# Handovers between the stages of a two-layer RWKV-7 / HGRN2 mixture-of-experts trunk: credits, store waits, first operands and the head norm's tile 0 moved

## The diff under test

Nothing of what is computed for the output changes. By stage:

- RWKV projection: the first two r tiles' products no longer wait for ScalarE's credit behind the key stores (`rv_act.open` comes first), and the last head sum is issued after r tile 0. The loop of the r products is unrolled. The wait for the value rows' stores moves from this stage's end to the loads in the scan that read them.
- RWKV scan: `ready` is awaited later; the last chunk's new state isn't formed.
- Experts: the clear of the gather buffer for the last expert stage is made one stage earlier.
- HGRN projection: tile 0's first choice is loaded by itself; ScalarE roots the mean by Ln and Exp (one table, loaded ahead) in place of Sqrt and two VectorE steps; the decays' exponentials of span 0 and the operands `q_bd`, `k_bd` of chunk 0 are formed at its end; the store of the last gate tile is awaited in the scan.
- HGRN scan: starts with chunk 0's operands there; loads gate tiles 0 and 1 and the second half of the output weights; makes the head norm of token tile 0 among its last four chunks; the last new state isn't formed.
- Routing of layer 1: its first output product needs only the barrier; the head sum of tile 1 stands between the halves of tile 0's product. The squares go to the buffer that the scaled rows take later.

The diff, cut to the core. RWKV:

```diff
                     sp.wait_ge(v_dve.sem, v_dve.after("copy", tile))
                     sp.dma_start(d.v_rows.rearrange("(i p) e -> p i e", p=P)[:, :, ds(tile * P, P)],
                                  mix[0][:, b, :].rearrange("p (i e) -> p i e", e=P)).then_inc(kept[b], 16)
-            for b in range(2):
-                sp.wait_ge(kept[b], 16 + 16 * KT + 16 * (KT // 2))
...
-            head_sums(KT - 1)
             rv_pe.open(pe)
             v_pe.open(pe)
+            pe.wait_ge(k_dve.sem, k_dve.after("k", KT - 2))
+            pe.wait_ge(mixed, 2 + KT * 5)
+            for tile in range(KT):
+                n = tile % 4
+                if tile == 1:
+                    head_sums(KT - 1)
+                    pe.wait_ge(unit_dve.sem, unit_dve.after("floor", KT - 1))
+                if n % 2 == 0:
+                    pe.wait_ge(ring_in[n // 2], 16 * (tile // 4) + 16 * 3)
+                pe.wait_ge(rv_act.sem, rv_act.after("copy", tile - 2))
+                product(n // 2, n % 2, mix[0], 2 * (n % 2)).then_inc(rv_pe.sem, 1)
             pe.wait_ge(k_dve.sem, k_dve.after("k", KT - 1))
-            pe.wait_ge(unit_dve.sem, unit_dve.after("floor", KT - 1))
-            for m in range(2):
-                pe.wait_ge(mixed, 2 + KT * (5 + m))
-                with pe.Fori(0, KT // 4) as trip:
-                    for n in range(4):
-                        tile = trip * 4 + n
-                        if n % 2 == 0:
-                            pe.wait_ge(ring_in[n // 2], 16 * trip + 16 * (2 * (m + 1) + 1))
-                        pe.wait_ge(rv_act.sem, rv_act.after("copy", tile + m * KT - 2))
-                        product(n // 2, n % 2, mix[m], 2 * (n % 2)).then_inc(rv_pe.sem, 1)
-                        if m == 1:
-                            pe.wait_ge(rv_act.sem, rv_act.after("copy", tile + KT))
-                            pe.wait_ge(v_dve.sem, v_dve.after("copy", tile - 2))
-                            for k in range(TT):
-                                mm = pe.transpose(psum[:, 4 + 2 * (n % 2) + k // 4, (k % 4) * P:(k % 4 + 1) * P],
-                                                  out[n % 2][:, k * P:(k + 1) * P], c.ident[:])
-                            mm.then_inc(v_pe.sem, 1)
+            pe.wait_ge(mixed, 2 + KT * 6)
+            with pe.Fori(0, KT // 4) as trip:
+                for n in range(4):
+                    tile = trip * 4 + n
+                    if n % 2 == 0:
+                        pe.wait_ge(ring_in[n // 2], 16 * trip + 16 * 5)
+                    pe.wait_ge(rv_act.sem, rv_act.after("copy", tile + KT - 2))
+                    product(n // 2, n % 2, mix[1], 2 * (n % 2)).then_inc(rv_pe.sem, 1)
+                    pe.wait_ge(rv_act.sem, rv_act.after("copy", tile + KT))
+                    pe.wait_ge(v_dve.sem, v_dve.after("copy", tile - 2))
+                    for k in range(TT):
+                        mm = pe.transpose(psum[:, 4 + 2 * (n % 2) + k // 4, (k % 4) * P:(k % 4 + 1) * P],
+                                          out[n % 2][:, k * P:(k + 1) * P], c.ident[:])
+                    mm.then_inc(v_pe.sem, 1)
 
         @block.gpsimd
...
+            rv_act.open(a)
             down_p = psum[:, 0:2, :].rearrange("p a t -> p (a t)")
...
             unit_keys(a, a_unit, a_scaled)
             for b in range(3):
                 a.wait_ge(kept[b], 16 + 16 * KT)
-            rv_act.open(a)
...
+            for b in range(2):
+                sp.wait_ge(lead.rows_kept[b], 16 + 16 * KT + 16 * (KT // 2))
             for b in range(2):
                 load_v(b, b)
...
+                    if chunk == 0:
+                        v.wait_ge(ready, 1)
+                    if chunk == CHUNKS - 1:
+                        continue
                     for h in range(2):
...
+                    if chunk == 0:
+                        t.wait_ge(ready, 1)
                     wanted(0, b, a_b)
```

Head norm and routing:

```diff
-            if hn is not None:
-                hn.load(sp, d.cm["gate"], 0, hn_gate_in)
-                outw.load_half(sp, 1)
             sp.dma_start(w[:, :, 0:GROUPS], io["moe_rg"][layer].rearrange("(k p) e -> p k e", p=P)).then_inc(loaded, 16)
...
                     sp.wait_ge(hn_finished, i + 1)
-                    if i + 1 < TT:
-                        hn.load(sp, d.cm["gate"], i + 1, hn_gate_in)
-                    else:
+                    if i + 2 < TT:
+                        hn.load(sp, d.cm["gate"], i + 2, hn_gate_in[i % 2])
+                    elif i + 1 == TT:
                         weights.load(sp, 5, UNITS[5].region)
...
             if hn is not None:
-                for tile in range(2):
-                    head_sums(tile)
+                t.sem_inc(hn_summed, 1)
             for i in range(TT):
                 for a in range(NH):
                     if i == 0 and hn is not None and a == 1:
+                        head_sums(1)
                         t.wait_ge(w_out_in[a], 16)
                     if hn is not None and a == 0:
                         t.wait_ge(hn_finished, i + 1)
...
             if hn is not None:
-                a.preload_act_table_set("natural_log_exp_and_others")
-                head_square(0)
-                for tile in range(2):
-                    head_inverse(tile)
-                    head_square(tile + 1)
+                a.sem_inc(hn_squared, 2)
+                a.sem_inc(hn_logged, 1)
+                a.sem_inc(hn_rooted, 1)
+                a.wait_ge(eps_set, 1)
+                head_inverse(1)
+                head_square(2)
             for i in range(TT):
                 a.wait_ge(added, i + 1)
                 if i:
                     a.wait_ge(squared, i)
...
+                if i >= 2:
+                    a.wait_ge(turned, i - 1)
+                    a.wait_ge(stored[i % 2], 16 * (i // 2))
+                a.activation(scaled[:, i % 2, :], h[:, i, :], ACT.Square, accum_out=mean[:, i:i + 1]).then_inc(squared, 1)
                 a.wait_ge(squared, i + 1)
...
@@ -1741,8 +1761,10 @@
                 g.wait_ge(gn_shifted, PAIRS)
                 gn.finish(g, u, TT - 1, gn_added, gn_finished)
             if hn is not None:
-                for tile in range(TT):
-                    g.wait_ge(hn_gate_in, 16 * tile + 16)
+                g.sem_inc(hn_finished, 1)
+                for tile in range(1, TT):
+                    if tile >= 2:
+                        g.wait_ge(hn_gate_in[tile % 2], 16 * (tile // 2))
                     g.wait_ge(hn_united, tile + 1)
                     hn.gated(g, u, tile).then_inc(hn_finished, 1)
             g.wait_ge(region_ready, 1)
```

Experts and HGRN projection:

```diff
                             ).then_inc(scattered[(n - 1) % 2], 16)
+                if n == STEPS - 1:
+                    g.wait_ge(x_turned, STEPS - 1)
+                    g.memset(e.x[0], 0.0).then_inc(x_zero, 1)
+            g.wait_ge(x_zero, 1)
             for b in range(2):
...
-            g.memset(e.x[0], 0.0).then_inc(cleared, 1)
-            g.wait_ge(cleared, 1)
+            g.sem_inc(cleared, 1)
             pool.open(g)
 
...
+    def set_zero(self, g):
+        g.memset(self.eps[:], RMS_EPS).then_inc(self.set_up, 1)
+        for z in (self.q_bd, self.k_bd):
+            g.memset(z[:], 0.0).then_inc(self.set_up, 1)
+
+    def exponentials(self, a, span, done):
+        a.activation(self.of_span(self.down, span), self.of_span(self.up, span), ACT.Exp).then_inc(done, 1)
+        a.activation(self.of_span(self.up, span), self.of_span(self.up, span), ACT.Exp, scale=-1.0).then_inc(done, 1)
+        ends = self.of_span(self.total, span).rearrange("p m (c t) -> p c m t", c=2)
+        pair = ds(span * 2, 2)
+        a.activation(self.e_mid[:, pair, :], ends[:, :, :, CHUNK // 2 - 1], ACT.Exp).then_inc(done, 1)
+        a.activation(self.e_end[:, pair, :], ends[:, :, :, CHUNK - 1], ACT.Exp).then_inc(done, 1)
+        a.activation(self.e_late[:, pair, :], self.late[:, pair, :], ACT.Exp).then_inc(done, 1)
+
+    def diagonal(self, v, to, source, factor, span, at):
+        for h in range(2):
+            rows = slice(h * HEAD, (h + 1) * HEAD)
+            mul = v.tensor_mul(to[rows, :, rows], self.of_span(source, span)[rows, :, at],
+                               self.of_span(factor, span)[rows, :, at])
+        return mul
...
+                if tile == 0:
+                    sp.dma_start(rows[0][:, 0, :], by_token[0:P, 0, :]).then_inc(first_choice, 16)
+                    sp.dma_start(rows[0][:, 1, :], by_token[0:P, 1, :]).then_inc(rows_in[0], 16)
+                    continue
                 sp.dma_start(rows[tile % 4], by_token[tile * P:(tile + 1) * P, :, :]).then_inc(rows_in[tile % 4], 16)
             for n in range(2, len(first.columns)):
...
-                a.wait_ge(mean_ready, i + 1)
-                a.activation(rms[:, i:i + 1], rms[:, i:i + 1], ACT.Sqrt).then_inc(rooted, 1)
+                a.wait_ge(squared, i + 1)
```

(156 more changed lines are left out.)

84 lines of the change are left out of this document (39 added, 45 removed).

## What the kernel has to compute

```python
D_MODEL = 1024; SEQ = 1024; DEPTH = 2; CHUNK = 64
RW_HEADS, RW_HEAD = 16, 64            # layer 0: RWKV-7
HG_HEADS, HG_DK, HG_DV = 8, 64, 128   # layer 1: HGRN2
MOE_EXPERTS, MOE_TOPK, MOE_FF = 32, 2, 512

h = x
for i in range(DEPTH):
    u = rms_norm(h, norm1_g[i])
    mix = rwkv7_mixer(u, ...) if i == 0 else hgrn2_mixer(u, ...)
    h = h + mix
    h = h + moe_ffn(rms_norm(h, norm2_g[i]), ...)   # top-1 group, top-2 experts, SwiGLU

# rwkv7_mixer: six token-shift mixtures of u; r, k, v = three 1024x1024 products;
# decay, a, gate by low-rank products; kk = unit keys of each head; then by token
def step(S, inp):
    sa = einsum('bhvk,bhk->bhv', S, -kk_t)
    S = S * w_t[:, :, None, :] + sa[..., None] * (kk_t * a_t)[:, :, None, :] \
        + v_t[..., None] * k_t[:, :, None, :]
    return S, einsum('bhvk,bhk->bhv', S, r_t)       # the last S is not returned

# hgrn2_mixer
proj = h @ w_in                                     # q 512, f 512, i 1024, g 1024 columns
q = silu(q); log_f = ...; k = (1 - lb) * sigmoid(-f)
def step(S, inp):                                   # one chunk of 64 tokens
    b = cumsum(gc, axis=2)
    o = einsum('bhtd,bhde->bhte', qc * exp(b), S)
    att = einsum('bhtd,bhsd,bhtsd->bhts', qc, kc, rel)
    o = o + einsum('bhts,bhse->bhte', att, vc)
    S = S * exp(b_end)[..., None] + einsum('bhsd,bhse->bhde', kc * exp(b_end - b), vc)
    return S, o
o = rms_norm(o, norm_g).reshape(B, T, D) * silu(g)  # the head norm and the gate
return o @ w_out
```

## Baseline

| | |
|---|---|
| time, median of 3 runs (least to most) | 2886.22 us (2885.84 to 2886.33) |
| the profiled execution's own time; its span | 2889.26 us; 2887.5 us |
| TensorE (PE) busy | 2622.3 us, 91% of the span |
| VectorE, ScalarE, GpSimd busy | 854.7, 571.4, 274.1 us |
| mean granted TensorE clock | 0.957 |
| HBM traffic | 216 GB/s over the span; slices near 400 GB/s in both expert stages |
| one table load of ScalarE | 1.28 us |

### Profiler output for the unedited kernel

How to read it: one execution, slowest core, us unless ns; L and a number is a source line. 1 busy time by engine, 2 the same in 40 slices (tenths; PEclk the granted TensorE clock), 3 DMA queues, 4 the chain that set the end, 5 groups by cost and what they waited for, 6 DMA issues and landing times. The chain is left out here.

```text
span 2887.5 us, 41050 instructions
## 1 busy us (share of the span) xinstructions
PE 2622.3 (91%) x17392; PEld 1413.7 (49%) x17392; DVE 854.7 (30%) x1589; ACT 571.4 (20%) x984; POOL 274.1 (9%) x348
## 2 busy tenths in 40 slices
PE   6998998999999977999999789998989599999993
PEld 3343444888887543444443344443935344444341
DVE  7333012677674341111111032020824411111113
ACT  4441001344443210000000011301633000000000
POOL 0000000133232001010000000000011101000000
PEclk9998999999999988999999989999989699999997
DMA  4432323333232435999999820251241489999995
GB/s 139 145 132 88 97 99 102 113 94 87 67 97 66 160 146 194 385 409 407 407 395 398 307 117 37 100 169 64 74 163 59 167 316 409 411 410 404 400 399 213
DMA packets 285004, 609.55 MB, mean 211 GB/s; under 512 B 37137, under 2 KB 154018, under 8 KB 282786
## 3 DMA queue, kind: packets, MB, share of 16 engines
q1 hardware_dynamic: 257762, 525.25, 49.4%
q10 hardware_dynamic: 13248, 48.24, 4.2%
q0 software_dynamic: 13824, 33.58, 3.0%
HBM read 537.80 MB, written 85.98 MB: 216 GB/s over the span
## 5 line engine op out<-in xcount | busy, mean ns | idle before, releaser
L2092 PE MATMUL moe_first_psum<-trunk_late,moe_first_x_t 128*128 128x512 f32 (+1 forms) x768 | 291.7, 602 | 7.2 <-DMA trunk_late<-in_moe_w_in 6.7
L2133 DVE TENSOR_TENSOR moe_first_act<-moe_first_silu,moe_first_psum 128x512 f32<-128x512 f32 x48 | 33.0, 687 | 698.9 <-ACT moe_first_silu L2149 698.9
L2476 PE MATMUL hproj_psum<-trunk_mixed,trunk_kept 128*128 128x512 f32 x512 | 220.0, 592 | 1.8 <-ACTq L72 1.8
L667 PE MATMUL proj_psum<-front_mix,trunk_late 128*128 128x512 f32 x480 | 208.7, 592 | 0.8 <-ACT trunk_late L774 0.8
L2092 PE MATMUL moe_first_psum<-trunk_mixed,moe_first_x_t 128*128 128x512 f32 (+1 forms) x544 | 196.1, 593 | 0.0
L2092 PEld LDWEIGHTS moe_first_psum<-trunk_late,moe_first_x_t 128*128 128x128 f32 (+1 forms) x768 | 110.5, 165 | 137.7 <-issue 136.9
L2092 PE MATMUL moe_first_psum<-trunk_early,moe_first_x_t 128*64 128x512 f32 (+1 forms) x480 | 172.5, 602 | 2.6 <-DVE moe_first_x_t L2124 2.6
L1626 PE MATMUL moe_route_psum<-trunk_late,trunk_mixed 128*128 128x512 f32 x384 | 169.5, 595 | 0.0
L2149 ACT ACTIVATE moe_first_silu<-moe_first_psum 128x512 f32<-128x512 f32 x48 | 28.7, 599 | 659.5 <-PE moe_first_psum L2092 659.5
L2476 PEld LDWEIGHTS hproj_psum<-trunk_mixed,trunk_kept 128*128 128x128 f32 x512 | 97.2, 190 | 124.6 <-issue 124.6
L2092 PE MATMUL moe_first_psum<-trunk_late,moe_first_act_t 128*64 128x512 f32 (+1 forms) x384 | 148.1, 594 | 0.0
(11 more groups left out here) (373 smaller groups left out, 3612.4 us busy)
## 6 DMA issues: line engine op xcount, KB each, us to landing
trunk_late<-in_moe_w_in SPq DMA_DIRECT2D x48, 2048.0 KB, 19.9
trunk_mixed<-in_moe_w_in SPq DMA_DIRECT2D x34, 2048.0 KB, 22.6
trunk_early<-in_moe_w_in SPq DMA_DIRECT2D x30, 2048.0 KB, 19.7
trunk_late<-in_moe_w_out SPq DMA_DIRECT2D x24, 2048.0 KB, 23.6
trunk_early<-in_moe_w_out SPq DMA_DIRECT2D x18, 2048.0 KB, 24.0
trunk_kept<-in_moe_w_in SPq DMA_DIRECT2D x16, 2048.0 KB, 22.4
trunk_mixed<-in_moe_w_out SPq DMA_DIRECT2D x14, 2048.0 KB, 22.4
trunk_kept<-in_moe_w_out SPq DMA_DIRECT2D x8, 2048.0 KB, 19.8
```

What stands on the lines that cost most here:

```text
L667: mm = pe.matmul(psum[:, bank + half, :], ring[slot][:, k, part * P:(part + 1) * P], src[:, k, half * HALF:(half + 1) * HALF], start=(k == ...
L2092: mm = t.matmul(e.psum[rows, bank + a, :], left[:, k0 + k, rows], weights.units[m % RING][:, k, a * HALF:(a + 1) * HALF], start=(part != " ...
L2133: v.tensor_mul(e.act[:], e.silu[:], e.value_p).then_inc(act_ready, 1)
L2476: mm = t.matmul(psum[:, 2 * (n % 2) + half, :], ring[n // 2][:, k, (n % 2) * P:(n % 2 + 1) * P], u[:, k, half * HALF:(half + 1) * HALF], s ...
```

## Forecast, written ahead of the run

The prediction took TensorE, busy 91% of the span, to bound the kernel, with its idle stretches at stage handovers removed. Terms 10.5 + 4 + 0.5 + 2 + 2.2 + 5.5 + 8 = 32.7 gave 2853.5 us, range 2843 to 2863.

## Timing with the edit

Faster: a run takes 1.3% less time than it did.

The changed kernel took 2848.86 us (median of 4 runs, 2846.70 to 2853.16) against 2886.27 us of the kernel before in the same comparison (4 runs, 2885.84 to 2886.90): 37.4 us faster, a ratio of 0.9865 with a 95% interval from 0.9853 to 0.9876. The forecast was 2853.5 us in a range from 2843 to 2863. The profiled execution of the changed kernel has a span of 2851.3 us, TensorE busy 2614.7 us (92%) and a mean granted clock of 0.964 (before: 2887.5 us, 2622.3 us, 0.957). Of the 36.2 us between the two spans, 28.6 are idle time of TensorE that went, and 7.6 are busy time, as the unread last states are left out and the rest runs more of its time at the higher clock.

What follows compares the result with a forecast made beforehand.

Steps and rivals of the forecast that it cites:

- RWKV projection: Between last key and first r product: two r tiles go first, tile 2 waits 3 to 4 us, about 10.5 gained.
- RWKV scan's start: RWKV scan: the 7.4 us wait loses the last value rows' landing, about 4; the unread state, about 0.5.
- Clear and table load: HGRN projection: a clear of 0.95 us goes per layer, 2 together; first choice alone and table load give about 2.2.
- HGRN scan's start: Of a 9.0 us wait a store and the first operands go, about 7, less a 1.28 table load: 5.5 gained.
- Into layer 1's routing: From last scan eviction to first output product: of 15.05 us, 3.5 of handover and slow start stay; about 8 gained.
- The forecast's rival of 2893 us: Whole kernel ends near 2893 us if denser TensorE work gets a clock about 1.5% lower, costing 39; chance of slower 0.02.

## Afterwards

### Why the forecast held, and where its steps missed

The forecast of 2853.5 us, 32.7 us faster, was in the right direction and 4.7 us short of the measured 37.4. Its frame held: TensorE bounds the kernel, the change removes idle time of TensorE at stage boundaries, and what is removed there reaches the end. With the RWKV projection's part alone undone the kernel took 2867.2 us for 2848.9, and layer 1's experts still began 15.6 us later, so the experts, whose weights move at about 400 GB/s, gave nothing back that is clear of the scatter. The kernel is faster because TensorE no longer stands at handovers, and because it no longer starts slowly behind the longest of them: in the profiled executions 28.6 of the 36.2 us are idle time that went, and 7.6 are busy time. 16.8 us come from the RWKV projection alone, 5.1 in the trace from two waits for stores, 11.4 to 12.4 from the way through the head norm into layer 1's routing. That the total came out near the forecast is in part luck: the term for tile 0's norm was too large (8 us for 3.5), and a second gate buffer that the forecast did not count brought 6.5.

**RWKV projection, forecast 10.5, measured 16.8.** This step missed in two ways. The forecast had ScalarE come free some 10 us behind the last head sum, which is near the 10.7 of the trace, and TensorE wait 3 to 4 us for it ahead of the third r tile. Behind the sum stands one r tile, so that wait fits a tile of about 7 us, while an r tile is 32 matmuls and 13.8 us. The trace after the change shows that ScalarE is ready in time:

```profile
242.37 1.88 PE L680 MATMUL proj_psum<-front_rinv,head_ones 128*128 128x512 f32 x4
244.28 1.23 DVE L554 TENSOR_SCALAR proj_hid<-proj_psum 128x1024 f32<-128x1024 f32 x1 [11.14 <-PE proj_psum L680]
...
254.93 1.02 ACT L802 ACTIVATE proj_out<-proj_psum 128x1024 f32<-128x1024 f32 x1 [5.97 <-DMA kka_cm<-trunk_late]
...
259.60 1.02 ACT L802 ACTIVATE proj_out<-proj_psum 128x1024 f32<-128x1024 f32 x1 [3.65 <-PE proj_psum L666]
```

The head sum ends at 244.25, ScalarE copies r tile 0 from 254.93 to 255.95, and r tile 1 is done at about 259.5, when its copy starts. So TensorE goes on without a wait, with 3.5 us to spare, and only the 1.3 us for VectorE's floor is left. The tile's length stood in the profile of the kernel before: 256 matmuls in 112.9 us for eight tiles. The missing wait makes up about half of the 6.3 us. The other half is a term that the forecast left out: behind its idle 10.15 us TensorE ran the first r tile at a granted clock of 0.50 (1.2 GHz) for 5 us. From its start to ScalarE's copy that tile took 16.9 us, where the one behind the 1.3 us of idle time in the changed kernel takes 14.0. With the idle time this slow start went too.

With the sum alone put back ahead of the r tiles the path was 3.4 us longer in the trace, and the kernel took 2853.5 us. The other 13.4 us went with ScalarE's early credit, but 1.8 of them are the clock of the head sum, which ran in 1.98 us in that execution and in 3.78 us in the kernel before. How much of this is the chance of an execution is seen in the old kernel with nothing but a second gate buffer: the same projection code took 2.7 us less than in the profiled kernel before, so the part is worth 14.1 to 16.8 us.

**RWKV scan's start, forecast 4 and 0.5.** Right in the mechanism: the wait went from 7.4 to 4.1 us, 3.4 for 4. With the wait for the value rows put back at the end of the projection it was 6.9 us. The scan itself took 429.8 us for 431.3 in this trace, but the kernel before with nothing but a second gate buffer added, whose scan still has the last state, shows 428.5. So the 0.5 us given to the unread last state can't be told from scatter.

**Clear and table load, forecast 3.2 in front of the HGRN projection and 1 in front of the final sum.** Too much. TensorE's wait fell from 23.0 to between 21.0 and 21.3 us. None of these parts but the split load was undone by itself; their shares are read from the rows. From the last scatter's issue to the first load it takes 9.27 us for 9.94, so the clear of 0.95 us is worth 0.7 (0.6 in layer 1: 9.12 for 9.71). From the end of the Square to the start of the scaled copy 1.74 us became 0.59, 1.15 us less: one table load of 1.28 us and two VectorE steps went, two short ScalarE steps came. The Trainium skill, page "ScalarE: Activation LUTs", section "What ACT_TABLE_LOAD costs", puts a load at about 1283 ns, and this trace agrees with 1.28 us; to that it adds a drain of about 1380 ns, of which these rows show nothing: the load starts 0.02 us after the record before it ends, and the next ACTIVATE follows 0.01 us behind the load:

```profile
1663.39 0.19 ACT L2495 ACTIVATION_READ_ACCUMULATOR trunk_late<-trunk_h 128x1 f32 x1
1663.60 1.28 ACT L2497 ACT_TABLE_LOAD   x1
1664.89 0.20 ACT L2497 ACTIVATE hproj_rms<-hproj_rms 128x1 f32<-128x1 f32 x1
```

Loading the first choice by itself brought at most 0.6 us (with one load for both choices put back, the stretch from the load's issue to ScalarE's first Square took 7.98 us, for 7.38 to 7.55 with the split and 7.48 to 7.59 in the old code): the first addition starts 0.6 us earlier, and then the second choice is waited for (0.65 us).

**HGRN scan's start, forecast 5.5.** Right: 9.04 us became 3.79, a gain of 5.25. The table load that the forecast placed between the last product and its Silu is in the trace:

```profile
1990.72 1.28 ACT L2598 ACT_TABLE_LOAD   x1 [9.69 <-PE hproj_psum L2535]
1992.01 1.02 ACT L2598 ACTIVATE trunk_hgrn_gate<-hproj_psum 128x1024 f32<-128x1024 f32 x1
```

Of the gain 2.3 us are the store's (with its wait put back TensorE stood for 6.1 us). The rest is put down to the first operands, which no run undid.

**Into layer 1's routing, forecast 8, measured 11.4 to 12.4.** This step named the wrong cause for most of the gain, and that its size came out near is luck. The forecast saw tile 0's norm alone and gave it 8 us. With that norm moved back into the routing and all else kept, the stretch from the HGRN scan's first matmul to the last logits was 3.5 us longer in the trace and still 7.9 us shorter than before. The kernel took 2852.5 us for 2848.9, which by time alone is not clear of the scatter. The larger part is the second gate buffer that the change brings along, which the forecast did not count: alone in the old kernel it took 6.5 us off the stretch and made the kernel faster at a ratio of 0.9973 (0.9962 to 0.9984). The other 1.4 us of the 7.9 lie at the start of the first output product and aren't traced to one edit. Before, gate tile 1 was loaded behind three 2 MB loads of weights, GpSimd waited 18.24 us for it, and TensorE stood 4.63 us and went on at a granted clock of 0.62 (16 matmuls in 8.83 us for 7.03). The Trainium skill, page "DMA: Bandwidth & Descriptors", section "Queues, rings and completion order", says that each DMA engine consumes the descriptors of a ring in ring order. The traces agree: the gate tile's 512 KB took some 18 us behind the weights, the next tile's 3.7 us with no weights ahead, and issued ahead of them the load caused no wait.

The norm's own term was too large. The forecast left 3.5 us for the handover and the slow start together. The handover alone is 5.1 us, and the product behind it starts at the 1.2 GHz level (granted clock 0.50 in the first 5 us) and takes 10.08 us for 16 matmuls that took 7.03 at 2.4 GHz when the norm was back in the routing. Of the 8.3 us by which the moved norm brings the first product forward, this slow start takes back 3.05 and the sum of tile 1, now between the halves of the product, 1.7; 3.5 us are left.

**The forecast's rival of 2893 us,** by a lower granted clock for denser work, did not come: the mean granted clock rose from 0.957 to 0.964.

The sum of the pieces (16.8 in the RWKV projection, 3.4 at its scan's start, 1.9 in front of the HGRN projection, 5.3 at its scan's start, 11.4 to 12.4 into the routing, 0.6 at the final sum) is 39.4 to 40.4 us, above the 37.4 of the medians and the 36.2 between the two profiled executions. The difference is of the size by which stretches of unchanged code moved between traces (up to 3.6 us each), and isn't traced further.

### What to carry to other kernels

Before a new wait is forecast behind a reordering, take the length of the covering work from the rows (here 256 matmuls in 112.9 us for eight tiles), since the 16 calls of a tile's product in the source are 32 matmuls in the trace. Count the slow start behind a long wait as a term of its own, both where a wait goes (2.9 us at the first r tile) and where one stays (3.05 us at the first output product). A small load that a consumer needs soon should be issued ahead of bulk prefetches, with a buffer of its own; when one change contains both such a buffer and a moved chain of work, look at the wait behind the first one too, as the buffer alone was worth 6.5 us, and the chain 3.5 on top. A store whose reader comes late in the next stage is best awaited at the reader: two such waits cost 5.1 us in the trace.

### What the runs showed of the hardware

- Whether the granted clock falls in a short wait differs between executions of the same code. Behind the same wait of 3.15 us four matmuls of 512 columns took 3.78 us at a granted clock of 0.50 (1.2 GHz) in the kernel before, and 1.98 at 1.00 (2.4 GHz) in the old kernel with nothing but a second gate buffer, whose code is the same there, and also with the head sum put first in the changed kernel.
- The same 16 matmuls of an output product took 10.08 us behind 5.16 us of idle time (granted clock 0.50, then 0.90), 8.83 behind 4.63 us (0.62 at first), and 7.03 at a granted clock of 1.00 right behind the head sums.
- A code line with one float32 matmul of 128x128 by 512 columns stands twice in the records: 16 such calls for a tile are 32 records, 0.43 us apart.
